# Adding neighbouring pairs of squares a second time on VectorE, for seven of the ten norm sums of a diffusion trunk on eight cores

## The chip, the cores and the metric

One Trainium2 chip, eight cores, each running the same program on its own share of the batch; no core writes to another. The metric is device microseconds of the slowest core. The profile pages name the engines PE (TensorE), PEld (its weight loads), DVE (VectorE), ACT (ScalarE), POOL (GpSimd) and SP (SyncE).

## What is computed

Two layers of a hybrid trunk on two groups of data: sixteen prompts of 256 tokens (cores 0 to 3) and four samples of 1024 tokens (cores 4 to 7), so that each core has 1024 tokens of 1024 channels. Each layer normalises its input, projects it for four token mixers, projects back with a gated residual, normalises again and runs a SwiGLU FFN with a gated residual. One last norm follows. Cut to what matters here:

```python
def _rms_norm(x, g):
    xf = x.astype(F32)
    y = xf * lax.rsqrt(jnp.mean(xf * xf, axis=-1, keepdims=True) + EPS)
    return (y * g.astype(F32)).astype(x.dtype)

def _layer(x, mod, s0, rotate, ...):
    h = _rms_norm(x, g_norm1) * (1.0 + sc1) + sh1
    proj = h @ w_in
    ...
    x = x + ga1 * (jnp.concatenate([ya, yb, yc, yd], axis=-1) @ w_out)
    h = _rms_norm(x, g_norm2) * (1.0 + sc2) + sh2
    gt, up = jnp.split(h @ w_ffn_in, 2, axis=-1)
    x = x + ga2 * ((jax.nn.silu(gt) * up) @ w_ffn_out)
    return x, s_new
```

The change concerns the mean of the squares over the 1024 channels.

## The kernel before

The activations lie transposed: channels on the 128 partitions, in eight tiles (kt 0 to 7), tokens along the free side, in two halves of 512. Weights stream through a ring of four slots in SBUF (`wring`), loaded by GpSimd's queue (line 1399) in a fixed order; a slot is loaded again once TensorE has used what it holds. PSUM's eight banks are four rings: `big` (three tiles, for all projections), `duo` and `turn` (two each) and `solo` (one, which the norm sums use). Every engine's order of work is written out by hand, and engines wait for each other through semaphores alone.

A norm sum is named (l, w, half): layer, first or second norm of the layer, half of the tokens. There are ten: four in each of the layers 0 and 1, and (2,0,0) and (2,0,1), the two halves of the last norm. Each goes like this:

- ScalarE squares each of the eight channel tiles into `sqb`, as bf16 (`act_sq`, line 811), once the tile's residual is there.
- VectorE adds each odd tile to the even tile ahead of it (`dve_pairs`, line 1093): four additions of 128x512, into `sqb[:, kt]` with kt 0, 2, 4 and 6.
- TensorE multiplies a matrix of 1/1024 with each of the four results, adding in PSUM (`pe_stats`, line 447). The product sums over the partitions and leaves the mean of the squares in every partition. It waits for each pair by itself.
- ScalarE makes the reciprocal root of it, by a logarithm and an exponential (`act_rs`, lines 820 and 823; line 815 brings the table in ahead).
- VectorE scales the activations by it (`dve_scale`, line 1103) and ScalarE shifts them into `hT` (`act_shift`, line 829), the right side of the following projections (`pe_project`, line 458). Those called with `fine` wait for `hT` tile by tile. The last norm ends in `dve_final` (line 1109) and the output transfers.

Where the ten stand in TensorE's order:

- (0,0,0) and (0,0,1): at the start, and in the head projections of layer 0 (`pe_heads`, `H1_AT`).
- (0,1,0) and (1,1,0): in the output projection (`pe_out_proj`, line 737), second half of the tokens, behind its third column tile (ct 2). On VectorE the pairs for kt 0 and 2 stand behind the residual (line 1315) of ct 0 of that half, those for kt 4 and 6 behind ct 1 (`dve_out_proj`). The residuals of ct 3 to 7 follow, with two scalings each behind 3 to 6.
- (0,1,1) and (1,1,1): in the FFN (`pe_ffn`) behind the first gate and up projection. Its pairs stand on VectorE behind all eight residuals, with the second step of a modulation (lines 1078 and 1080) behind them. ScalarE makes the last four of its squares, then the first SiLU (line 1032), then the root, then the second SiLU. A gate tile in PSUM becomes free when its SiLU has read it, an up tile when VectorE's product with it (line 1324) has.
- (1,0,0) and (2,0,0): in the FFN's second product (line 772), behind the first of the eight column tiles of the second half. Their pairs follow the residuals of the first half, kt 0 behind ct 3, kt 2 behind ct 5, kt 4 and 6 behind ct 7 (`dve_ffn`).
- (1,0,1): in the head projections of layer 1, behind the first (u 0). Its pairs stand behind the residuals of ct 6 and 7 of the FFN, and behind them on VectorE come the two multiplications of each head projection by the rope tables (lines 1127 and 1128), with two scalings of this norm behind each of the first four. TensorE combines the two with lines 465 and 466, one unit later.
- (2,0,1): the last thing that TensorE does.

`sq_done` counts the squares, `sq_pair` the pairs. All additions go into `sqb` in place.

Of the kernel before, what the change touches and what calls it, by code (L numbers as in the profile page):

```python
# [9 lines left out]
ALU = mybir.AluOpType  # L10
# [13 lines left out]
FFN_MODS_AT = (12, 15, 19, 23, 27, 31, 35)  # L24
FFN_H1 = {1: (0, 1), 2: (2, 3, 4), 3: (5, 6, 7)}
H1_AT = (3, 0)
UNITS = [(s, h, half) for half in range(2) for s in range(2) for h in range(4)]
LN_KS = math.log(0.125)
NSLOT = 4
# [203 lines left out]
def _emit(counts, final):  # L233
# [12 lines left out]
    with contextlib.ExitStack() as st:  # L246
        prog = Prog(nc, st, counts, final)
# [19 lines left out]
        ones_bf = T("ones_bf", [128, 128], BF16)  # L267
# [5 lines left out]
        sqb = T("sqb", [128, 8, 512], BF16)  # L273
# [113 lines left out]
        lg128_done = Sig(prog, "lg128_done")  # L387
        mask_done = Sig(prog, "mask_done")
        sq_pair = Sig(prog, "sq_pair")
        n_done = Sig(prog, "n_done")  # L390
        modA_done = Sig(prog, "modA_done")
        mod_done = Sig(prog, "mod_done")
# [49 lines left out]

        def pe_stats(e, l, w, half):
            pst = solo.take(e, 'stats', l, w, half)
            for kt in range(0, 8, 2):
                e.wait_ge(sq_pair.sem, sq_pair.at(l, w, half, kt))
                ins = e.matmul(pst[:], lhsT=ones_bf[:], rhs=sqb[:, kt, :], start=(kt == 0), stop=(kt == 6))  # L447
            ins.then_inc(solo.full.mark('stats', l, w, half), 1)

        def pe_project(e, wv_kt, l, w, half, *key, fine=False):  # L450
# [10 lines left out]
        def pe_rope(e, l, u):  # L461
            s, h, half = UNITS[u]
            e.wait_ge(big.by_dve.sem, big.by_dve.at('qk', l, s, h, half))
            ps2 = duo.take(e, 'rope', l, u)
            e.matmul(ps2[:], lhsT=ident, rhs=raw[:, 0, u % 2, :], start=True, stop=False)  # L465
            e.matmul(ps2[:], lhsT=Pm, rhs=raw[:, 1, u % 2, :], start=False, stop=True).then_inc(duo.full.mark('rope', l, u), 1)  # L466

        def pe_heads(e, l):

            for u, (s, h, half) in enumerate(UNITS):  # L470
                name = ('rk', l) if s == 0 else ('rq', l)
                if half == 0 and h == 0:
                    e.wait_ge(*w_here(name))
                wv = wview(name)
                pe_project(e, lambda kt: wv[:, kt, h, :], l, 0, half, 'qk', l, s, h, half, fine=(s == 0 and h == 0))
                if u == 0:
                    e.wait_ge(rope_in.sem, rope_in.at())
                if u > 0:
                    pe_rope(e, l, u - 1)
                if u == H1_AT[l]:  # L480
                    pe_stats(e, l, 0, 1)
                if l == 0 and u in (10, 13):
                    pe_mod(e, l, 4 + (u - 10) // 3)
# [341 lines left out]
        def act_shift(e, l, w, half, kt):  # L825
            if half == 0 and kt == 0:
                e.wait_ge(mod_done.sem, mod_done.at(l, 6 * w + 1))
            e.wait_ge(n_done.sem, n_done.at(l, w, half, kt))
            e.activation(out=hT[:, kt, HS[half]], in_=ntmp[:, kt % 4, :], func=AF.Identity,  # L829
                         bias=mod_l[l][:, 24 * w + kt:24 * w + kt + 1], scale=1.0).then_inc(h_done.mark(l, w, half, kt), 1)  # L830
# [16 lines left out]
        def act_heads(e, l):  # L847
            for u, (s, h, half) in enumerate(UNITS):
                if u == H1_AT[l]:
                    if l == 0:  # L850
                        for kt in range(8):
                            act_sq(e, 0, 0, 1, kt)
                    act_rs(e, l, 0, 1)
                e.wait_ge(duo.full.sem, duo.full.at('rope', l, u))
                e.activation(out=QK[:, s, h, HS[half]], in_=duo.of('rope', l, u)[:], func=AF.Copy).then_inc(  # L855
                    duo.by_act.mark('rope', l, u), 1)
                if H1_AT[l] <= u < H1_AT[l] + 4:
                    for kt in (2 * (u - H1_AT[l]), 2 * (u - H1_AT[l]) + 1):
                        act_shift(e, l, 0, 1, kt)
# [229 lines left out]
        def dve_pairs(e, l, w, half, *kts):  # L1089

            for kt in kts:
                e.wait_ge(sq_done.sem, sq_done.at(l, w, half, kt + 1))
                e.tensor_tensor(out=sqb[:, kt, :], in0=sqb[:, kt, :], in1=sqb[:, kt + 1, :], op=ALU.add).then_inc(  # L1093
                    sq_pair.mark(l, w, half, kt), 1)

        def dve_scale(e, l, w, half, kt):

            if kt == 0:
                e.wait_ge(modA_done.sem, modA_done.at(l, w))
                e.wait_ge(rs_done.sem, rs_done.at(l, w, half))  # L1100
            if half or kt >= 4:
                e.wait_ge(h_done.sem, h_done.at(l, w, half - (kt < 4), (kt - 4) % 8))
            e.scalar_tensor_tensor(out=ntmp[:, kt % 4, :], in0=xT[:, kt, HS[half]], scalar=modA_l[l][:, 8 * w + kt:8 * w + kt + 1],  # L1103
                                   in1=rs_n[:, half, :], op0=ALU.mult, op1=ALU.mult).then_inc(n_done.mark(l, w, half, kt), 1)
# [17 lines left out]
        def dve_heads(e, l):  # L1122
            e.wait_ge(cs_in.sem, cs_in.at(l))
            for u, (s, h, half) in enumerate(UNITS):
                pst = big.of('qk', l, s, h, half)
                e.wait_ge(big.full.sem, big.full.at('qk', l, s, h, half))
                e.tensor_tensor(out=raw[:, 0, u % 2, :], in0=pst[:], in1=cosT[:, HS[half]], op=ALU.mult)  # L1127
                e.tensor_tensor(out=raw[:, 1, u % 2, :], in0=pst[:], in1=sinP[:, HS[half]], op=ALU.mult).then_inc(
                    big.by_dve.mark('qk', l, s, h, half), 1)
                if u == H1_AT[l] and l == 0:  # L1130
                    dve_pairs(e, 0, 0, 1, 0, 2, 4, 6)
                if H1_AT[l] <= u < H1_AT[l] + 4:
                    for kt in (2 * (u - H1_AT[l]), 2 * (u - H1_AT[l]) + 1):
                        dve_scale(e, l, 0, 1, kt)
                if l == 0 and u in (10, 13):
                    dve_mod_fin(e, l, 4 + (u - 10) // 3)
# [351 lines left out]
def build_program():  # L1488
    counts = {}
    _emit(counts, final=False)  # L1490
    return _emit(counts, final=True)
# [175 lines left out]
```

## Time and profile before

| | |
|---|---|
| time of the kernel, median of 3 runs | 854.17 us (854.07, 854.17 and 856.15) |
| profiled execution, span of the slowest core (core 3) | 849.7 us |
| spans of the eight cores in it | 843.0 to 849.7 us |
| median less that span | 4.5 us |
| TensorE busy | 773.5 us, 5184 products |
| VectorE busy | 343.9 us, 577 instructions |
| ScalarE busy | 311.0 us, 529 instructions |
| granted TensorE clock, mean | 0.989 of full speed |

The profiled execution is given by its span, from the first to the last instruction of a core; the times of the runs also hold what lies around it. Times in the rows are microseconds from the start of the span, durations of one instruction in the groups nanoseconds. A product of 128x512 is shown with 379 ns, but products are pipelined: the distance from start to start says what one occupies.

### The profile page before, as it was taken

Reading aid. Unit: us, or ns where it says so; the run is one execution under the profiler, and the core shown is the slowest. Engines: PE = TensorE matmul, PEld = TensorE weight load, DVE = VectorE, ACT = ScalarE, POOL = GpSimd, SP = SyncE. Lnnn points to the kernel's source line nnn. Section 1 sums busy time; section 2 is a strip of 40 time slices with the busy share of each in tenths; the row PEclk is TensorE's granted clock in tenths of the full one; section 3 lists DMA queues with packets and bytes.
Section 4 is the critical chain, followed back from the end, with each engine's and each line's share of the span. In section 5 each row is a group of like instructions: output and inputs, shape, how many; then the busy total and the mean of one; then the engine's idle time right before and its main releaser. Section 6 shows DMA issues by size and latency. Waiting matters only on the chain.

```text
span 849.7 us, 14200 instructions; the slowest of 8 cores (843.0 to 849.7 us)
## 1 busy us (share of the span) xinstructions
PE 773.5 (91%) x5184; PEld 358.3 (42%) x5184; DVE 343.9 (40%) x577; ACT 311.0 (37%) x529; POOL 111.2 (13%) x140
## 2 busy tenths in 40 slices
PE   1158999889999999999999999989999999999994
PEld 0023445534444444444444444544444444444441
DVE  3256465766722222231146646675641111211143
ACT  3236345666911111131134336587831111111211
POOL 1010170410110101101110052310110000001110
PEclk9998999999999999999999999999999999999998
DMA  7999595786849998569999263676549353329993
GB/s 183 154 228 154 81 159 116 131 140 130 128 81 150 160 160 140 92 116 140 152 148 154 39 116 62 122 132 111 78 85 178 60 97 58 61 42 153 152 197 133
DMA packets 33538, 105.68 MB, mean 124 GB/s; under 512 B 2240, under 2 KB 2752, under 8 KB 33216
## 3 DMA queue, kind: packets, MB, share of 16 engines
q0 software_dynamic: 27712, 92.22, 66.0%
q1 hardware_dynamic: 5760, 12.55, 4.3%
q8 instruction: 45, 0.74, 0.3%
q14 instruction: 21, 0.17, 0.1%
HBM read 191.72 MB, written 5.24 MB: 232 GB/s over the span
## 4 chain that ended last, share of the span: by engine, by line
PE 82%; DMA 7%; DVE 3%; issue 3%; ACT 3%; POOL 1%; SPq 0%; DVEq 0%; ACTq 0%; POOLq 0%
PE ps L458 48%; PE ps L772 18%; PE ps L737 5%; DMA wring<-w_rk 4%; PE ps L511 3%; DMA xT_sb<-xT 2%; DMA wring<-w_ada 1%; PE ps L584 1%; PE ps L439 1%; PE ps L465 1%; PE ps L466 1%; PE ps L447 1%; DVE ntmp L1103 1%; ACT sqb L811 1%; DVE xT_sb L1109 1%
## 5 line engine op out<-in xcount | busy, mean ns | idle before, releaser
L458 PE MATMUL ps<-hT,wring 128*128 128x512 bf16 x1984 | 447.2, 382 | 9.4 <-DMA wring<-w_rk 7.5
L458 PEld LDWEIGHTS ps<-hT,wring 128*128 128x128 bf16 x1984 | 192.3, 98 | 246.0 <-issue 22.5
L772 PE MATMUL ps<-arena,wring 128*128 128x512 bf16 x704 | 152.6, 379 | 0.0
L1324 DVE TENSOR_TENSOR arena<-ps,arena 128x512 bf16<-128x512 f32 x88 | 60.8, 691 | 226.5 <-PE ps L458 223.6
L1032 ACT ACTIVATE arena<-ps 128x512 f32<-128x512 f32 x88 | 52.6, 597 | 232.2 <-PE ps L458 232.2
L772 PEld LDWEIGHTS ps<-arena,wring 128*128 128x128 bf16 x704 | 68.9, 98 | 83.0
L1315 DVE SCALAR_TENSOR_TENSOR xT_sb<-ps,mod,xT_sb 128x512 f32<-128x512 f32 x64 | 48.0, 750 | 129.6 <-PE ps L772 109.9
L811 ACT ACTIVATE sqb<-xT_sb 128x512 bf16<-128x512 f32 x80 | 47.1, 622 | 119.3 <-DVE xT_sb L1315 110.1
L737 PE MATMUL ps<-yTm,wring 128*128 128x512 bf16 x256 | 57.9, 379 | 1.1 <-ACT yTm L970 0.9
L439 PE MATMUL ps<-wring,silu_c 128*32 128x128 bf16 x768 | 16.9, 235 | 42.7 <-DMA wring<-w_ada 39.5
L829 ACT ACTIVATE hT<-ntmp,mod 128x512 bf16<-128x512 f32 x64 | 43.0, 712 | 30.5 <-DVE ntmp L1103 30.1
L1399 POOL DMA_DIRECT2D wring<-w_ffi x22 | 15.7, 714 | 277.9 <-PE ps L439 210.3
L1103 DVE SCALAR_TENSOR_TENSOR ntmp<-xT_sb,modA,rs_n 128x512 f32<-128x512 f32 x64 | 44.6, 746 | 7.2 <-ACT rs_n L823 7.2
L1399 POOL DMA_DIRECT2D wring<-w_ffo x32 | 22.9, 715 | 175.8 <-PE ps L772 98.6
L737 PEld LDWEIGHTS ps<-yTm,wring 128*128 128x128 bf16 x256 | 24.7, 97 | 31.2 <-issue 1.7
L855 ACT ACTIVATE arena<-ps 128x512 bf16<-128x512 f32 x32 | 19.1, 597 | 50.4 <-PE ps L466 50.4
L439 PEld LDWEIGHTS ps<-wring,silu_c 128*32 128x32 bf16 x768 | 12.5, 103 | 50.5 <-issue 50.3
L1127 DVE TENSOR_TENSOR arena<-ps,arena 128x512 bf16<-128x512 f32 x32 | 22.1, 690 | 25.2 <-PE ps L458 25.1
L511 PE MATMUL ps<-wring,hT 128*128 128x512 bf16 x128 | 29.3, 379 | 0.1
L1399 POOL DMA_DIRECT2D wring<-w_ada x24 | 17.3, 723 | 87.7 <-PE ps L458 33.5
L1255 DVE TENSOR_TENSOR arena<-ps,dmaskT 128x512 bf16<-128x512 f32 x32 | 20.6, 685 | 13.2 <-PE ps L567 13.1
L1093 DVE TENSOR_TENSOR sqb<-sqb 128x512 bf16<-128x512 bf16 x40 | 16.1, 420 | 19.6 <-ACT sqb L811 19.6
(136 smaller groups left out, 539.3 us busy)
## 6 DMA issues: line engine op xcount, KB each, us to landing
wring<-w_ada POOLq DMA_DIRECT2D x24, 1024.0 KB, 15.5
wring<-w_ffi POOLq DMA_DIRECT2D x22, 1024.0 KB, 10.7
wring<-w_ffo POOLq DMA_DIRECT2D x32, 704.0 KB, 8.6
wring<-w_dg POOLq DMA_DIRECT2D x4, 1088.0 KB, 13.9
xT_sb<-xT SPq DMA_DIRECT2D x16, 256.0 KB, 10.5
wring<-w_wo POOLq DMA_DIRECT2D x4, 1024.0 KB, 10.5
yT<-xT_sb SPq DMA_DIRECT2D x16, 256.0 KB, 4.1
wring<-w_rk POOLq DMA_DIRECT2D x2, 1024.0 KB, 20.9
```

The source lines that it names most:

```text
L439: ins = e.matmul(prow[g * 32:(g + 1) * 32, 0:128].rearrange("p (q j) -> p q j", q=4), lhsT=silu_c[:, kt, :], rhs=wv[:, kt, :, g, :], start ...
L458: ins = e.matmul(pst[:], lhsT=wv_kt(kt), rhs=hT[:, kt, HS[half]], start=(kt == 0), stop=(kt == 7))
L511: ins = e.matmul(pst[:], lhsT=hT[:, kt, c * 128:(c + 1) * 128], rhs=wv[:, kt, :], start=(kt == 0), stop=(kt == 7))
L737: ins = e.matmul(pst[:], lhsT=wv[ct // 4][:, kt, (ct % 4) * 128:(ct % 4 + 1) * 128], rhs=yT[:, kt, HS[half]], start=(kt == 0), stop=(kt == 7))
L772: ins = e.matmul(pst[:], lhsT=wv[:, j, :], rhs=act[:, j, HS[half]], start=(j == 0), stop=(j == 21))
L811: e.activation(out=sqb[:, kt, :], in_=xT[:, kt, HS[half]], func=AF.Square).then_inc(sq_done.mark(l, w, half, kt), 1)
L829: e.activation(out=hT[:, kt, HS[half]], in_=ntmp[:, kt % 4, :], func=AF.Identity, bias=mod_l[l][:, 24 * w + kt:24 * w + kt + 1], scale=1.0 ...
L1032: e.activation(out=sgt[:, n % 2, :], in_=big.of('G', l, j, half)[:], func=AF.Silu).then_inc(big.by_act.mark('G', l, j, half), 1)
L1103: e.scalar_tensor_tensor(out=ntmp[:, kt % 4, :], in0=xT[:, kt, HS[half]], scalar=modA_l[l][:, 8 * w + kt:8 * w + kt + 1], in1=rs_n[:, half ...
L1315: e.scalar_tensor_tensor(out=xT[:, ct, HS[half]], in0=pst[:], scalar=mod_l[l][:, gate + ct:gate + ct + 1], in1=xT[:, ct, HS[half]], op0=AL ...
L1324: e.tensor_tensor(out=act[:, j, HS[half]], in0=big.of('Up', l, j, half)[:], in1=sgt[:, n % 2, :], op=ALU.mult).then_inc(big.by_dve.mark('U ...
L1399: e.dma_start(out=wring[:, slot_of[i], 0:n], in_=d_w[name[0]][_chunk_row(name)], max_dma_last_dim=8192).then_inc(slot_in[slot_of[i]].mark( ...
```

## The change

For the sums in `FOURS`, VectorE adds the result of the pair at kt 2 to that at kt 0, and the result at kt 6 to that at kt 4, each directly behind the later of its two pairs and behind a wait for it. TensorE multiplies the two results in place of the four, and waits for `sq_four` in place of `sq_pair`. The other three sums are as before. No transfer and no ScalarE instruction changes. The sums of four squares are rounded to bf16 once more.

```diff
+FOURS = ((0, 1, 0), (0, 1, 1), (1, 0, 0), (1, 0, 1), (1, 1, 0), (1, 1, 1), (2, 0, 0))
...
+        sq_four = Sig(prog, "sq_four")
...
         def pe_stats(e, l, w, half):
             pst = solo.take(e, 'stats', l, w, half)
-            for kt in range(0, 8, 2):
-                e.wait_ge(sq_pair.sem, sq_pair.at(l, w, half, kt))
-                ins = e.matmul(pst[:], lhsT=ones_bf[:], rhs=sqb[:, kt, :], start=(kt == 0), stop=(kt == 6))
+            if (l, w, half) in FOURS:
+                for kt in (0, 4):
+                    e.wait_ge(sq_four.sem, sq_four.at(l, w, half, kt))
+                    ins = e.matmul(pst[:], lhsT=ones_bf[:], rhs=sqb[:, kt, :], start=(kt == 0), stop=(kt == 4))
+            else:
+                for kt in range(0, 8, 2):
+                    e.wait_ge(sq_pair.sem, sq_pair.at(l, w, half, kt))
+                    ins = e.matmul(pst[:], lhsT=ones_bf[:], rhs=sqb[:, kt, :], start=(kt == 0), stop=(kt == 6))
             ins.then_inc(solo.full.mark('stats', l, w, half), 1)
...
                 e.wait_ge(sq_done.sem, sq_done.at(l, w, half, kt + 1))
                 e.tensor_tensor(out=sqb[:, kt, :], in0=sqb[:, kt, :], in1=sqb[:, kt + 1, :], op=ALU.add).then_inc(
                     sq_pair.mark(l, w, half, kt), 1)
+                if (l, w, half) in FOURS and kt in (2, 6):
+                    e.wait_ge(sq_pair.sem, sq_pair.at(l, w, half, kt))
+                    e.tensor_tensor(out=sqb[:, kt - 2, :], in0=sqb[:, kt - 2, :], in1=sqb[:, kt, :], op=ALU.add).then_inc(
+                        sq_four.mark(l, w, half, kt - 2), 1)
```

## Rows read from the trace of the kernel before

**Rows 1.** The page: span, busy times by engine, and the chain that ended last.
```profile
span 849.7 us, 14200 instructions; the slowest of 8 cores (843.0 to 849.7 us)
PE 773.5 (91%) x5184; PEld 358.3 (42%) x5184; DVE 343.9 (40%) x577; ACT 311.0 (37%) x529; POOL 111.2 (13%) x140
PE 82%; DMA 7%; DVE 3%; issue 3%; ACT 3%; POOL 1%; SPq 0%; DVEq 0%; ACTq 0%; POOLq 0%
```

**Rows 2.** One line's instructions, lines 1093 and 447: count, min/median/max ns.
```profile
L1093 DVE TENSOR_TENSOR sqb<-sqb x40: 413/419/427, 9.7 to 838.8; 128x512 bf16<-128x512 bf16 x40
L447 PE MATMUL ps<-sqb,ones_bf x40: 376/379/607, 18.3 to 839.3; 128*128 128x512 bf16 x40
```

**Rows 3.** Timeline around (0,1,0): start, us, instruction, [idle before it, releaser].
```profile
204.35 0.75 DVE L1093 TENSOR_TENSOR sqb<-sqb 128x512 bf16<-128x512 bf16 x2
205.41 0.75 DVE L1315 SCALAR_TENSOR_TENSOR xT_sb<-ps,mod,xT_sb 128x512 f32<-128x512 f32 x1 [0.31 <-PE ps L737]
206.08 0.75 DVE L1093 TENSOR_TENSOR sqb<-sqb 128x512 bf16<-128x512 bf16 x2
...
206.87 1.03 PE L447 MATMUL ps<-sqb,ones_bf 128*128 128x512 bf16 x4
```

**Rows 4.** Timeline around (0,1,1) and behind it.
```profile
220.74 1.03 PE L447 MATMUL ps<-sqb,ones_bf 128*128 128x512 bf16 x4
220.74 0.43 DVE L1093 TENSOR_TENSOR sqb<-sqb 128x512 bf16<-128x512 bf16 x1 [0.61 <-ACT sqb L811]
...
221.60 3.62 PE L458 MATMUL ps<-hT,wring 128*128 128x512 bf16 x16
...
225.57 0.81 PE L458 MATMUL ps<-hT,wring 128*128 128x512 bf16 x3 [0.35 <-DMA wring<-w_ffi]
```

**Rows 5.** Timeline of VectorE: line 1167 needs what line 1157 writes.
```profile
128.77 0.42 DVE L1157 TENSOR_TENSOR arena<-arena,sdec 128x256 f32<-128x256 f32 x1
129.30 0.42 DVE L1167 TENSOR_TENSOR yTm<-arena,ps 128x256 f32<-128x256 f32 x1
```

**Rows 6.** Timeline around (2,0,1): a pair and the product that waits for it.
```profile
837.81 0.42 DVE L1093 TENSOR_TENSOR sqb<-sqb 128x512 bf16<-128x512 bf16 x1
...
838.37 0.38 PE L447 MATMUL ps<-sqb,ones_bf 128*128 128x512 bf16 x1 [0.91 <-DVE sqb L1093]
```

**Rows 7.** Timeline around (1,0,0).
```profile
416.47 0.43 DVE L1093 TENSOR_TENSOR sqb<-sqb 128x512 bf16<-128x512 bf16 x1 [0.49 <-ACT sqb L811]
...
419.37 1.03 PE L447 MATMUL ps<-sqb,ones_bf 128*128 128x512 bf16 x4
```

**Rows 8.** Timeline of TensorE: the products of (1,1,0), (1,1,1) and (2,0,0).
```profile
595.49 1.03 PE L447 MATMUL ps<-sqb,ones_bf 128*128 128x512 bf16 x4
...
609.29 1.03 PE L447 MATMUL ps<-sqb,ones_bf 128*128 128x512 bf16 x4
...
802.77 1.03 PE L447 MATMUL ps<-sqb,ones_bf 128*128 128x512 bf16 x4
```

**Rows 9.** Waits for ScalarE's SiLU: core 1 (total, times, longest), then core 3's timeline.
```profile
PE ps L458 <- ACT arena L1032: 1.0, 2, 0.5
...
616.06 4.26 PE L458 MATMUL ps<-hT,wring 128*128 128x512 bf16 x19 [0.54 <-ACT arena L1032]
```

**Rows 10.** Timeline around (1,0,1), layer 1's head projections.
```profile
455.20 1.12 PE L447 MATMUL ps<-sqb,ones_bf 128*128 128x512 bf16 x4
455.38 0.42 DVE L1093 TENSOR_TENSOR sqb<-sqb 128x512 bf16<-128x512 bf16 x1 [0.55 <-ACT sqb L811]
...
457.91 1.41 DVE L1103 SCALAR_TENSOR_TENSOR ntmp<-xT_sb,modA,rs_n 128x512 f32<-128x512 f32 x2 [0.70 <-ACT rs_n L823]
...
460.77 0.38 PE L465 MATMUL ps<-arena,spbf_sb 128*128 128x512 bf16 x1 [0.55 <-DVE arena L1128]
```

**Rows 11.** Busy time (count) of PE, PEld, DVE, ACT, POOL by stretch; clock, DMA share, GB/s.
```profile
60.00:74.00 14.00, 9.81 (x31) 3.34 (x30) 7.16 (x13) 7.29 (x15) 0.22 (x1) 0.76 1.01 145
445.00:475.00 30.00, 28.84 (x132) 12.35 (x130) 18.25 (x30) 13.49 (x23) 1.91 (x3) 1.00 0.69 115
```

## The prediction

> **What bounds the kernel now.** I read the page first: its line of busy times, and the chain that ended last [rows 1]. TensorE is busy 773.5 of 849.7 us and is 82% of that chain, VectorE 344 us and 3%. So a product taken off TensorE is worth its time only where TensorE is the one that is late, and an addition put on VectorE costs only where TensorE stands behind it. The groups by line say what is traded: 40 pair additions at line 1093 (419 ns each) and 40 products at line 447 [rows 2]. The rest of the argument is local, so I read the timeline around each of the seven changed norm sums. The reader is to see in each: when TensorE arrives at its first product, when VectorE starts the last pair, and what stands behind both.
>
> **Price of one product.** Four in a row start at 220.74 and the next instruction starts at 221.60 [rows 4]: 0.86 us for four, 0.215 us each. The 379 ns in the groups is the length of one in a pipeline, not what it occupies. 14 products go (7 sums times 2): at most 14 x 0.215 = 3.0 us, 0.35% of 854.17. About 0.3% (2.56 us) is what a measurement of this kernel can tell from no change, so even the whole gain barely passes it.
>
> **Price of one addition.** The new one must wait for the pair just before it. The row nearest to that is line 1167, which needs the result of line 1157: 1157 starts at 128.77, takes 0.42, and 1167 starts at 129.30 [rows 5]. So 0.53 from start to start, then 0.42 of its own: its result stands 0.53 us later than the pair's. Two pairs that need nothing of each other take 0.75 together, 0.33 apart [rows 3]. Once the last sum ends, TensorE's product starts 0.14 later: the pair from 837.81 ends at 838.23, its product starts at 838.37 [rows 6]. So a last pair that starts at t lets the last product start at t + 0.42 + 0.14 = t + 0.56 now, and at t + 0.53 + 0.56 = t + 1.09 after. The bounds: nothing added, if the second addition runs beside the pair, and 0.53. I take 0.53, since the row has the same kind of dependence on the same engine.
>
> The Trainium skill, VectorE: DVE Perf Modes, section "The DRAIN you can't avoid", says that a semaphore between chained VectorE operations costs nothing extra. By that a dependent addition would start 0.33 after its pair like an independent one, and the sum below would come out 0.6 us lower. The 0.53 of the trace decides against it.
>
> **The seven sums.** Of the ten, (0,0,0), (0,0,1) and (2,0,1) stay as they are; the first changed one starts after 200 us, so nothing ahead of it moves.
>
> (1,0,0) and (2,0,0), inside the last products of each FFN. The last pair starts at 416.47 and TensorE arrives at 419.37, 2.9 us later [rows 7]. VectorE is idle between, so the addition (done by 417.4) is hidden by that gap; if the gap were gone it would cost up to 0.53. (2,0,0) has the same picture, with its products at 802.77 [rows 8]. Gain: 2 x 0.43 = **-0.86 us**.
>
> (0,1,0) and (1,1,0), inside the output projection. TensorE arrives at 206.87, just behind the pairs that start at 206.08 [rows 3]. After: the pairs at 204.35 and 204.68, the new addition 205.21 to 205.63. VectorE's residual of line 1315, which started at 205.41, starts some 0.14 later; it hides the rest in the 0.31 it had been idle. Then the pairs at 206.22 and 206.55, the second new addition 207.08 to 207.50, the second product at 207.65 and the next instruction at 207.87. Before it was 206.87 + 0.86 = 207.73. So the two products saved are eaten by a wait of 0.57: +0.14 each, and (1,1,0), whose products are at 595.49 [rows 8], has the same distances. What stands behind the second addition on VectorE is the next residual, 0.28 later; it frees a PSUM tile that TensorE wants only three column tiles later, so nobody waits. ScalarE's logarithm comes 0.14 later too. **+0.28 us**. Bounds for each: -0.43 if the addition were free, +0.14.
>
> (0,1,1) and (1,1,1), behind the first two projections of the FFN. TensorE arrives at 220.74, and the last pair starts at that same moment, held by ScalarE's squares [rows 4]. Second product at 220.74 + 1.09 = 221.83, next instruction at 222.05 in place of 221.60: TensorE leaves 0.45 later. But it stands soon anyway: 0.35 on a weight transfer at 225.57 [rows 4], and what that leaves behind ScalarE's SiLU (line 1032), for which core 1 waits 0.5 at each of the two places, with no transfer in the way [rows 9]. At 616.06 it is 0.54 [rows 9]. That chain on ScalarE (squares, two table loads, root, SiLU) doesn't hang on these products: they end 1 us or more before its logarithm is reached. So the delay goes into the standing wait: **0**. If that cover were gone: +0.45 and, with a pair that starts 0.08 after TensorE's arrival at 609.29 [rows 8], about +0.50. VectorE's two modulation steps behind the addition move by the same, into idle time.
>
> (1,0,1), in the head projections of the second layer. TensorE arrives at 455.20, the last pair starts at 455.38 [rows 10]. The last product starts now at 455.94 and after at 456.47: TensorE has one product in place of three to wait with, and leaves 0.53 later. Here nothing takes it back. VectorE's rope multiplications and its scaling by the root (line 1103, at 457.91) follow in one string, and TensorE already waits for it: 0.55 at 460.77, then 0.20 three times more. Root, scaling, multiplications and TensorE all move: **+0.53 us**. Bounds: 0 to +0.53.
>
> **Sum**: -0.86 + 0.28 + 0 + 0.53 = -0.05 us. The sum is made on an execution of 849.7 us span, 4.5 below the median of the runs; what lies around the span is not touched, so I put the difference on the median: 854.17 - 0.05 = **854.1 us**.
>
> **Rivals.** *All 14 products pay*: TensorE is 82% of the chain, and in (1,0,0) and (2,0,0) the saving is clean. That gives 854.17 - 3.0 = 851.2. Against it: five of the seven have the last pair within 0.8 us of TensorE's arrival. Chance 0.05.
>
> *The second addition is nearly free*: it starts 0.33 behind its pair, like an independent one [rows 3], or less. With (0,1,0) and (1,1,0) at -0.06 each and (1,0,1) at +0.33: -0.65, 853.5; wholly free, -1.72, 852.4. Against it the row of 0.53. Chance 0.10. (The Trainium skill's page VectorE: DVE Perf Modes, in the section named above, has the rule behind this case.)
>
> *The cover fails*: the 0.45 and 0.50 at the two second halves are not taken back, because the SiLU chain is late by the same. +0.9, 855.1. For it: VectorE is a link before that chain. Against it: its work moves only behind the last pair. Chance 0.10.
>
> *The clock falls* (the slower side): with (1,0,1) TensorE has more idle time, in pieces, just as a stage starts that waits for VectorE. In the stretch from 60 to 74 us it is busy 9.81 of 14 us and the granted clock is 0.76 of full speed [rows 11]; between the levels of 2.4 and 1.2 GHz that is 6.7 us at the lower, or 3.4 us lost. The same from 455 on would give 854.1 + 3.4 = 857.5. It decides as soon as there is one such fall, in any stage. Against it: from 445 to 475 TensorE is busy 28.84 of 30 us with a granted clock of 1.00 [rows 11], and would be still at about 28.4. Chance 0.03.
>
> **How the numbers follow.** The forecast has 0.72. The range goes from 852.9 (part of the free addition) to 855.4 (the cover failing, and 0.3 for the spread of the runs, one of which lay 2 us above the others). Faster by over 0.3% is the first rival alone, 0.05; slower the last and 0.01 for the spread of the runs, 0.04; within 0.3% the rest, 0.91.
>
> **What would show it.** Line 447 with 26 products, line 1093 with 40 and a new line with 14 additions of about 419 ns. At (1,0,0) and (2,0,0) two products in a row and no wait. At the other five one wait of TensorE on VectorE of 0.5 to 1.1 us, about 4 us in all. At the start of the FFN the standing waits of 0.35 and 0.54 nearly gone. In the second layer the wait at line 465 as before, all moved. It is wrong if new additions start under 0.45 us behind their pair, if the waits on ScalarE at the start of the FFN stay whole, or if the granted clock is below 0.98 in any of these stretches.

## The result and the profile after

The changed kernel takes 857.42 us (median of 20 runs) against 854.08 us for the kernel before on the same chip (20 runs). The ratio, which leaves disturbed runs out while the medians hold them, is 1.0034 with a 95% interval of 1.0021 to 1.0048, or about +2.9 us on 854.17. Ratios, not medians, carry what follows. The 0.34% is above the 0.3% named as what a measurement can tell. Its interval reaches down to 0.21%, but not to zero. And the time is outside the predicted range of 852.9 to 855.4. The prediction was wrong.

Page of the changed kernel, the lines that answer to [rows 1]:

```profile
span 854.7 us, 14186 instructions; the slowest of 8 cores (843.7 to 854.7 us)
...
PE 773.3 (90%) x5170; PEld 357.6 (42%) x5170; DVE 349.6 (41%) x591; ACT 311.6 (36%) x529; POOL 110.3 (13%) x140
...
q8 instruction: 45, 0.74, 0.4%
...
PE 81%; DMA 7%; DVE 4%; issue 4%; ACT 2%; POOL 0%; SPq 0%; DVEq 0%; ACTq 0%; POOLq 0%
```

14 products fewer, 14 additions more, and the span of the profiled execution is 5.0 us longer (849.7 before). No engine's busy time explains it: TensorE's fell by 0.2 us. In the chain, "issue" (time in which an engine waited for nothing that the profile shows) has gone from 3% to 4%. That isn't the answer either. To one more digit it is 2.9% before and 3.6% after, and it is 3.4% in kept, an experiment below that loses nothing. The cause is among such idle times, but the page's sum of them doesn't show it.

First the places where the change was made. Timeline of the changed kernel, core 3, around (0,1,0), (0,1,1), (1,0,0) and (1,0,1), to be held against [rows 3, 4, 7, 10]. Line 1100 is the pair, 1104 the new addition, 450 the product, 744 the output projection, 779 the FFN's second product, 465 the projections:

```profile
208.26 0.42 DVE L1104 TENSOR_TENSOR sqb<-sqb 128x512 bf16<-128x512 bf16 x1
...
209.26 0.75 DVE L1100 TENSOR_TENSOR sqb<-sqb 128x512 bf16<-128x512 bf16 x2
...
209.92 0.38 PE L450 MATMUL ps<-sqb,ones_bf 128*128 128x512 bf16 x1
210.12 0.42 DVE L1104 TENSOR_TENSOR sqb<-sqb 128x512 bf16<-128x512 bf16 x1
...
210.69 0.38 PE L450 MATMUL ps<-sqb,ones_bf 128*128 128x512 bf16 x1 [0.39 <-DVE sqb L1104]
...
223.84 0.38 PE L450 MATMUL ps<-sqb,ones_bf 128*128 128x512 bf16 x1
223.93 0.43 DVE L1100 TENSOR_TENSOR sqb<-sqb 128x512 bf16<-128x512 bf16 x1 [0.61 <-ACT sqb L818]
224.46 0.43 DVE L1104 TENSOR_TENSOR sqb<-sqb 128x512 bf16<-128x512 bf16 x1
...
225.03 0.38 PE L450 MATMUL ps<-sqb,ones_bf 128*128 128x512 bf16 x1 [0.81 <-DVE sqb L1104]
...
419.62 0.42 DVE L1104 TENSOR_TENSOR sqb<-sqb 128x512 bf16<-128x512 bf16 x1
...
422.00 0.59 PE L450 MATMUL ps<-sqb,ones_bf 128*128 128x512 bf16 x2
...
457.57 0.43 DVE L1100 TENSOR_TENSOR sqb<-sqb 128x512 bf16<-128x512 bf16 x1 [0.55 <-ACT sqb L818]
458.10 0.42 DVE L1104 TENSOR_TENSOR sqb<-sqb 128x512 bf16<-128x512 bf16 x1
...
458.67 0.38 PE L450 MATMUL ps<-sqb,ones_bf 128*128 128x512 bf16 x1 [0.90 <-DVE sqb L1104]
```

- A new addition starts 0.53 behind the pair it needs (223.93 to 224.46, 457.57 to 458.10), as forecast.
- (1,0,0): the addition is done at 420.04, TensorE arrives at 422.00 and makes both products without a wait.
- The other five sums have one wait each. The waits of that core for line 1104 are 3.3 us in all (0.4 to 0.9 each); the forecast said about 4 (0.5 to 1.1 each).
- (1,0,1): the last product starts 1.10 behind the last pair; the forecast said 1.09.

So all of the local picture came out. Two stretches measure it, each as the mean over the eight cores of the difference in the trace, after less before. From the first output projection to the end of (1,0,1)'s sum it is 269.95 - 269.68 = **+0.27 us** (the forecast's terms for that stretch: +0.14 + 0 - 0.43 + 0.53 = +0.24). From the second output projection to the end it is 265.07 - 265.32 = **-0.25 us** (forecast +0.14 + 0 - 0.43 = -0.29). What became slower lies in neither stretch, but in the head projections and the attention of layer 1 (its second layer): 119.06 against 117.73 us in the mean, 120.5 against 118.4 on the slowest core. There the change did nothing at all. A single execution says little of such a difference: among the nine profiles of this document whose instructions stand there as they did before, that of the kernel before is the shortest, and they go from 117.7 to 118.8 us in the mean. The seven others go from 118.2 to 120.7. (The stretch ahead of the first output projection is 1.7 us longer too, but its code is unchanged, and eight profiles of the same code spread from 183.7 to 185.7.)

The waits in 500 to 600 us, TensorE of core 1 of the changed kernel (total, times, longest):

```profile
PE ps L591 <- issue: 2.8, 1, 2.8
PE ps L614 <- issue: 0.8, 1, 0.8
```

and its timeline at that place:

```profile
543.61 2.08 PE L591 MATMUL ps<-arena,wring 128*32 128x256 bf16 x68
...
546.07 0.85 PE L591 MATMUL ps<-arena,wring 128*32 128x256 bf16 x24
...
549.76 0.52 PE L591 MATMUL ps<-arena,wring 128*32 128x256 bf16 x12 [2.84 <-issue]
```

Line 591 is line 584 of the kernel before: the taps of the convolution, runs of small products with weights of 128 by 32. The kernel before, core 3, same place:

```profile
539.79 2.08 PE L584 MATMUL ps<-arena,wring 128*32 128x256 bf16 x68
...
542.25 1.18 PE L584 MATMUL ps<-arena,wring 128*32 128x256 bf16 x36
...
543.83 1.08 PE L584 MATMUL ps<-arena,wring 128*32 128x256 bf16 x32
```

36 products in one string before; after, 24, then 2.84 us in which TensorE stands in the middle of the string with no semaphore to wait for, then the other 12.

**Counting to the place.** The trace has every weight load, product and semaphore wait of TensorE in order. Each removed product is three of them (load, wait, product): six per changed sum, 24 ahead of this attention stage, 42 in all. I numbered the records in order, from 1, with seven more of the program's start and end that are none of these. (Cores 0 and 6 lack some records in these two profiles.) The idle times of TensorE without a releaser, in the two attention stages, of the cores whose records are complete:

```
kernel   instruction  mod 256  line   idle before it, us (cores 1, 3, 5, 7, 2, 4)
before      1980        188    taps       1.10 0.83 0.82 1.37 0.28 -
before      2237        189    read_out   0.91 0.36 0.91 0.37 0.84 0.56
before      8380        188    read_out   0.63 1.18 0.63 0.36 -    -
after       1980        188    taps       0.55 0.83 0.77 1.58 0.27 -
after       2237        189    read_out   0.91 0.64 0.64 2.28 0.56 0.58
after       7612        188    read_out   0.76 -    -    -    -    -
after       7868        188    taps       2.84 1.04 -    1.06 1.06 1.87
after       8381        189    line 694   -    -    0.75 -    -    -
```

Where several cores stop, they stop at the same instruction, and all of these are 188 or 189 modulo 256. The row of queue q8 above says what comes in such pieces: 45 packets of kind "instruction" with 0.74 MB, 16,384 bytes each; TensorE's 11,492 loads, products and waits before are 44.9 times 256. Two of the kernels below have 232 and 256 instructions more (shift and pad256), and their pages have one packet more, 46. TensorE's program arrives in blocks of 256 instructions, and where a block isn't there yet, TensorE stands. (The Trainium skill, Runtime: NRT & Kernel Launch, section "Instruction fetch mechanics", says that instruction memory is refilled in blocks of 16 KiB, or 256 instructions; the trace agrees. It also says that crossing a boundary is "mostly hidden". Most crossings here are: of about 264 on the six cores before, 15 show a stop of 0.27 us or more. The others cost up to 2.84 us in this table, and there the measurement decides.)

The packets of that queue bear it out. Fetches of a block, and when TensorE goes on at the next block start:

```
kernel, core   packet           TensorE goes on   packet start to there   idle
before  3      540.00-540.90        542.60              2.60               none
after   3      544.17-545.40        546.89              2.71               1.04
after   1      547.49-548.42        549.76              2.27               2.84
shift   3      546.09-547.00        548.47              2.38               3.93
```

In each idle case of this table TensorE resumes 2.3 to 2.7 us behind the start of the packet. Over all sixteen profiles there are 224 stops of more than 0.25 us at a block start. In 212 of them TensorE resumes 2.2 to 2.8 us behind the start of the last packet, in the other twelve up to 4.0 us behind it. How late the packet comes differs. In the kernel before (the table's first row) it starts when TensorE has some 170 instructions of the block still ahead of it. In the changed kernel on core 1 it starts at 547.49, 0.57 us after TensorE has finished the block and stands (546.92). In shift, an experiment below, it starts 1.55 us after that.

Removing 24 instructions moved this block start from a place where it was covered into the middle of the taps, where on core 1 the 256 instructions from 7612, at 542.82, to 7868 are through at 546.92 (549.76 - 2.84), in 4.1 us. That was the theory. The rivals were that something of the additions or the shortened sums costs after all, and that the clock falls.

### The profile page after: what moved, and what is told of

It is laid out like the page before. It is cut to its first block, busy times and chain, and to the rows that moved or that the text cites. A ratio compares the mean times of both kernels' runs of the same rounds, so it can differ in the third digit from the quotient of the medians.

```text
span 854.7 us, 14186 instructions; the slowest of 8 cores (843.7 to 854.7 us)
## 1 busy us (share of the span) xinstructions
PE 773.3 (90%) x5170; PEld 357.6 (42%) x5170; DVE 349.6 (41%) x591; ACT 311.6 (36%) x529; POOL 110.3 (13%) x140
## 4 chain that ended last, share of the span: by engine, by line
PE 81%; DMA 7%; DVE 4%; issue 4%; ACT 2%; POOL 0%; SPq 0%; DVEq 0%; ACTq 0%; POOLq 0%
PE ps L465 49%; PE ps L779 18%; DMA wring<-w_rk 4%; PE ps L518 3%; PE ps L744 3%; PE ps L591 2%; DMA xT_sb<-xT 2%; DMA wring<-w_ada 2%; PE ps L441 1%; DVE ntmp L1114 1%; ACT sqb L818 1%; PE ps L472 1%; PE ps L473 1%; DVE xT_sb L1326 1%; PE ps L614 1%
```

## The experiments

All are compared with the kernel before on the same chip. *Place* is by how many instructions TensorE's stream is moved against before at layer 1's attention, modulo 256; *idle* the time that TensorE stood without a releaser at block starts between 520 and 580 us in the profiled execution, mean and largest of six cores. It comes from one execution of each kernel, while a ratio is over many.

```
label        ratio   95%               place   idle mean/max, us
(before)     -       -                   0      0.47 / 1.18
(the change) 1.0034  1.0021 - 1.0048   -24      1.56 / 3.60
kept         1.0003  0.9994 - 1.0011     0      0.18 / 0.63
shift        1.0027  1.0013 - 1.0040   -24      3.23 / 5.25
late3        0.9991  0.9981 - 1.0001     0      0.22 / 1.18
vec          0.9994  0.9985 - 1.0003     0      0.23 / 0.63
first4       1.0039  1.0019 - 1.0059   -24      1.21 / 1.59
tens         1.0016  1.0002 - 1.0029   -24      2.02 / 4.69
two_kept     0.9995  0.9985 - 1.0005     0      0.55 / 1.18
pad128       1.0066  1.0043 - 1.0089  +128      3.38 / 4.97
pad256       1.0004  0.9993 - 1.0015     0      0.33 / 1.46
after24      1.0004  0.9986 - 1.0022     0      0.26 / 0.91
pad64        1.0019  1.0009 - 1.0029   +64      0.93 / 1.37
pad192       1.0011  0.9998 - 1.0024   -64      2.79 / 4.60
placed       0.9996  0.9985 - 1.0007     0      0.13 / 0.63
placed_two   0.9981  0.9969 - 0.9994     0      0.28 / 0.63
```

**kept**: the change, with the instructions put back. In each changed sum two products of one column, each with its load and a wait, stand ahead of the two real ones; TensorE's stream has its old length everywhere.

```diff
             if (l, w, half) in FOURS:
+                for kt in (0, 2):
+                    e.wait_ge(sq_pair.sem, sq_pair.at(l, w, half, kt))
+                    e.matmul(pst[:, 0:1], lhsT=ones_bf[:], rhs=ones_bf[:, 0:1], start=True, stop=True)
                 for kt in (0, 4):
```

> The kernel after, with two products of one column added ahead of the two real ones in each of the seven changed sums, each with its own wait for a pair, so that TensorE's stream has as many instructions ahead of every later stage as in the kernel before. The one-column products go into the tile that the real ones then overwrite. Theory A (the 16 KB blocks of TensorE's instructions end at other products: in both traces the idle times of TensorE that nothing explains end at instruction 188 or 189 of a block of 256): the idle time of 1.0 to 2.8 us at line 591 of the second layer goes, those at instruction 8380 come back, and the time is that of the kernel before within 1 us, 854 to 855. Theory B (VectorE's additions cost more than the timeline around them shows): the time stays at 857, 3 us above. Theory C (the difference lies in the transfers of the first 200 us and has nothing to do with the change): the time is anywhere from 854 to 858, and the part from 456 us to the end is as long as in the kernel after.

853.78 against 853.95 us: the loss is gone, with every addition and every shortened sum still there. The interval (0.9994 to 1.0011) doesn't meet that of the change (1.0021 to 1.0048).

**shift**: the kernel before, untouched but for 116 one-column products ahead of TensorE's first modulation. These are 232 instructions, 24 short of a block.

```diff
             e.wait_ge(const_set.sem, const_set.at())
+            for _ in range(116):
+                e.matmul(ps[7][:, 0:1], lhsT=ones_bf[:], rhs=ones_bf[:, 0:1], start=True, stop=True)
```

> The kernel before, with 116 products of one column at the very start, where TensorE waits 17 us for the first weights: 232 instructions, so that from there on every product stands 24 instructions (256 less 232) earlier in its block, as the products of the second layer's attention do in the kernel after. No sum is changed and VectorE has nothing added. Theory A: in the second layer TensorE stands idle at the taps (line 584) at instruction 188 of a block, by 1.0 to 2.8 us on most cores, and the time is 1 to 3 us above the kernel before; the first layer moves too, by an amount that only its own profile can tell. Theory B: no change, 854. Theory C: no change.

856.75 against 853.95 us, without any part of the change. Its timeline, core 3:

```profile
543.68 0.85 PE L584 MATMUL ps<-arena,wring 128*32 128x256 bf16 x24
...
548.47 0.52 PE L584 MATMUL ps<-arena,wring 128*32 128x256 bf16 x12 [3.94 <-issue]
```

The string of 36 breaks behind the same 24 products as in the changed kernel. In kept (core 3) it is whole:

```profile
544.67 1.37 PE L594 MATMUL ps<-arena,wring 128*32 128x256 bf16 x36
...
546.30 1.08 PE L594 MATMUL ps<-arena,wring 128*32 128x256 bf16 x32
```

**late3**: the change for the last three sums alone, behind layer 1's attention, so that the place is 0 there.

```diff
-FOURS = ((0, 1, 0), (0, 1, 1), (1, 0, 0), (1, 0, 1), (1, 1, 0), (1, 1, 1), (2, 0, 0))
+FOURS = ((1, 1, 0), (1, 1, 1), (2, 0, 0))
```

> The change for the last three sums alone: (1,1,0), (1,1,1) and (2,0,0). TensorE's stream is that of the kernel before up to 595 us. Theory A: no idle time at the taps of the second layer, +0.14 at (1,1,0), 0 at (1,1,1), -0.43 at (2,0,0): 854 within 0.5 us. Theory B: three sevenths of the 3 us, +1.3, 855.4. Theory C: no change that is not noise.

853.50 against 853.95 us, no loss.

**vec**: VectorE's 14 additions alone, into the odd tile between them; TensorE multiplies four as before. ScalarE's squares of the other half wait until the tile is free.

```diff
+                if (l, w, half) in FOURS and kt in (2, 6):
+                    e.wait_ge(sq_pair.sem, sq_pair.at(l, w, half, kt))
+                    e.tensor_tensor(out=sqb[:, kt - 1, :], in0=sqb[:, kt - 2, :], in1=sqb[:, kt, :], op=ALU.add).then_inc(
+                        sq_four.mark(l, w, half, kt - 2), 1)
```

> The kernel before on TensorE, with the 14 additions on VectorE: the sum of two pairs goes into the odd tile between them, which nothing reads, and TensorE still multiplies all four pairs. ScalarE's squares of the second half wait for the addition too. Theory A: no more than +0.3 us, since no product is moved in TensorE's stream and VectorE has idle time at each place; 854.1 to 854.5. Theory B: all of the 3 us, 857. Theory C: no change.

853.37 against 853.95 us: the additions on VectorE cost nothing that can be told.

**first4**: the change for the first four sums alone, the counterpart of late3: `FOURS` is `((0, 1, 0), (0, 1, 1), (1, 0, 0), (1, 0, 1))`.

> The change for the first four sums alone: (0,1,0), (0,1,1), (1,0,0) and (1,0,1). All 24 instructions that move the second layer's attention in TensorE's stream are gone, as in the kernel after; the last three sums are as before. Theory A (the blocks of TensorE's instructions): idle time at the taps of the second layer at instruction 7868 on most cores, and nearly all of the difference, 2 to 3.5 us above the kernel before: 856 to 857.5. Theory B (VectorE's additions): four sevenths of it, but that one has already fallen with the additions alone at 853.4. Theory C (noise of the transfers): 854.

856.39 against 854.37 us, the whole loss, with only 24 instructions gone. Of the seven sums it is these four that matter, and the local terms give only +0.24 for them.

**tens**: TensorE's half alone. No addition; the seven sums multiply the pairs at 2 and 6 and leave out the pairs at 0 and 4, so that their mean lacks half of the channels.

```diff
-                for kt in (0, 4):
-                    e.wait_ge(sq_four.sem, sq_four.at(l, w, half, kt))
-                    ins = e.matmul(pst[:], lhsT=ones_bf[:], rhs=sqb[:, kt, :], start=(kt == 0), stop=(kt == 4))
+                for kt in (2, 6):
+                    e.wait_ge(sq_pair.sem, sq_pair.at(l, w, half, kt))
+                    ins = e.matmul(pst[:], lhsT=ones_bf[:], rhs=sqb[:, kt, :], start=(kt == 2), stop=(kt == 6))
```

> TensorE's half of the change alone: in the seven sums only the pairs of kt 2 and 6 are multiplied, the pairs of kt 0 and 4 are left out of the sum, and VectorE adds nothing more. TensorE's stream is as long as in the kernel after. No product waits for a second addition, so by the timelines the two products saved count at (0,1,0), (1,1,0), (1,0,0) and (2,0,0), 4 x 0.43 = 1.7 us; at (0,1,1) and (1,1,1) they end in the wait for ScalarE's SiLU and at (1,0,1) in that for VectorE. Theory A: -1.7 and the idle time of the blocks, +2 to +3.5, together 854 to 856. If the blocks cost nothing: 852.3. If all 14 products counted: 851.

856.14 against 854.37 us. Less work on TensorE, nothing added on any engine, and slower. The two local stretches gain 0.8 us each in the trace (268.90 and 264.52 us), so the saving of the products is real, and what the moved block starts cost takes more than that.

**two_kept**: only the two clean sums, `FOURS = ((1, 0, 0), (2, 0, 0))`, with kept's two one-column products.

> The change where the timeline gives it a clean gain, (1,0,0) and (2,0,0), with the two products of one column in each, so that the length of TensorE's stream is that of the kernel before. Theory A: -0.86, and some 0.1 for the one-column products: 853.2, and no idle time at the taps of the second layer.

854.71 us, ratio 0.9995: a gain of 0.4 us within an interval of twice that, where 0.8 was expected. Not told from nothing.

**pad128, pad64, pad192, pad256**: the kernel before with 64, 32, 96 and 128 one-column products where shift has 116: half, a quarter and three quarters of a block, and a whole one as the control.

> The kernel before with 64 products of one column at the start: every later product stands 128 instructions, half a block, later in its block. No sum is changed. Theory A: the time changes, by 1 us or more either way, by where the ends of the blocks now fall among the small products of the two attention stages; which way can't be said from the profiles so far. If blocks don't matter: 854 within 0.7.

> The kernel before with 32 products of one column at the start: a quarter of a block later. Theory A: another time than 854, by where the ends of the blocks fall; with 24 earlier (+2.3) and 128 later (+5.6) slower, a place that is better than the one before is possible, 851 to 858. If only the number of blocks counted: 854.

> The kernel before with 96 products of one column at the start: three quarters of a block later, or 64 instructions earlier. Theory A: another time than 854, 851 to 860. Together with the others it gives the time at five places of the block.

> The kernel before with 128 products of one column at the start, 256 instructions: a whole block, so every later product stands at the same place in its block as before. This is the control for the padded kernels. Theory A (where a product stands in its block): the time of the kernel before, 853.5 to 855, no idle time at the taps of the second layer. If it is the padding itself that costs, by its time at the start or by the clock: above 857, as with 116 products (856.8) and 64 products (861.4).

128 products, a whole block, cost nothing that can be told (1.0004, 0.9993 to 1.0015); 64, half of them, cost 0.66%, the most of any run. So neither the padding's own time nor its being there costs, only where it puts the block starts. pad128, timeline of core 3, two strings of taps that break at instructions 7869 and 8124 (189 and 188 modulo 256):

```profile
542.38 1.07 PE L584 MATMUL ps<-arena,wring 128*32 128x256 bf16 x30
...
544.72 1.29 PE L584 MATMUL ps<-arena,wring 128*32 128x256 bf16 x38 [1.27 <-issue]
...
547.84 1.07 PE L584 MATMUL ps<-arena,wring 128*32 128x256 bf16 x31
...
552.61 0.37 PE L584 MATMUL ps<-arena,wring 128*32 128x256 bf16 x1 [3.70 <-issue]
```

The size doesn't follow the idle time of one profile closely. pad192 has 2.79 us of it in layer 1 and little loss: 1.0011, with an interval that includes 1. Why is open: counted in the same way, its stops in layer 0 (125 to 185 us) are 1.22 us in the mean against 1.39 before, so nothing there makes up for it. The paddings move layer 0's attention too, and in pad64 the stops there are 3.03 us. So its loss can't be put on layer 1 alone.

**after24**: the change, whole, with 12 one-column products at the start. These 24 instructions put layer 1's attention back to its old place.

> The kernel after, unchanged in its sums, with 12 products of one column at the start: the 24 instructions that the first four sums took out are put back, ahead of everything. The second layer's attention stands in its blocks as in the kernel before; the first layer's stands 24 instructions later than in either. Theory A: no idle time at the taps of the second layer; the time is below that of the kernel after by 2 to 3 us, 854 to 855.5, but for what the first layer's own blocks do. If the change's local waits were the cause: 857.

856.13 against 855.75 us, ratio 1.0004. With 1.0034 for the change alone (on another chip), this is the closest pair: 12 products at the start of the program, and the loss can no longer be told. The interval is wide (0.9986 to 1.0022), and kept is the firmer of the two.

**placed, placed_two**: an attempt to place both attention stages. 96 products at the start move layer 0's attention by 192, and 64 waits on a semaphore fulfilled long before, in layer 0's FFN, put layer 1's back to 0. placed has nothing else; placed_two also has the change of two_kept.

```diff
             e.wait_ge(const_set.sem, const_set.at())
+            for _ in range(96):
+                e.matmul(ps[7][:, 0:1], lhsT=ones_bf[:], rhs=ones_bf[:, 0:1], start=True, stop=True)
...
+                        if l == 0 and half == 0 and j % 2 and j < 16:
+                            e.wait_ge(const_set.sem, const_set.at())
```

> The kernel before with two kinds of filling in TensorE's stream and no change to any sum: 96 products of one column at the start, 192 instructions, which set the first layer's attention at the place where the kernel with 96 of them had 0.04 us of idle time at the starts of blocks between 125 and 185 us (2.3 in the kernel before); and 64 waits that are long fulfilled, one ahead of every second product of the first half of the first layer's last product, which bring the second layer's attention back to the place of the kernel before (256 in all). Theory A: the idle time at block starts is small in both layers, 0 to 0.5 us each, and the kernel is faster than the one before by up to 2 us, less what the transfer of w_ada at 175 us takes back: 852 to 854 beside 854.2. If the first layer's idle time is hidden by that transfer: no change. If placing doesn't carry over from one kernel to another: 854 to 858.

> The same filling, and the change at (1,0,0) and (2,0,0) alone, with two one-column products in each of the two. Theory A: the time of the kernel with the filling alone less 0.8: 851 to 853.5.

placed gave nothing that can be told (0.9996), and its trace says why: the stops in layer 0 are 1.41 us in the mean against 1.39 before, so the placing failed there. The 2.3 us and the 0.04 us of the expectation were not the same thing. The 2.3 (2.29) has a wait for VectorE in it that stands at instruction 2493 by chance and is no stop of this kind, 0.86 to 0.96 us on each core. Core 3 before:

```profile
167.03 0.63 PE L439 MATMUL ps<-wring,silu_c 128*32 128x128 bf16 x32 [0.96 <-DVE arena L1255]
```

The 0.04 counts instructions 188 and 189 alone and leaves out the one stop that the padding brings, at line 633 (instruction 2751, 191 modulo 256), which is 0.1 to 2.9 us in placed. placed_two, 854.54 against 855.85 us, or 0.9981, is the only version whose interval lies below 1, some 1.6 us. By the ratios it is ahead of both kernels, but 0.2% is less than the 0.3% named above, it is one interval of fifteen, and it overlaps those of placed and two_kept. So whether it is a gain, and from what, stays open.

**The pattern over all runs**: the eight kernels whose blocks start in layer 1's attention where they did before lie from 0.9981 to 1.0004; the seven moved ones, the change among them, from 1.0011 to 1.0066 (six of the seven intervals lie above 1, that of pad192 doesn't).

**The clock** as a rival: windows of the changed kernel, core 3, columns as in [rows 11] (TensorE's busy time stands behind the length, the granted clock third from the end),

```profile
445.00:475.00 30.00, 27.94 (x128) 11.91 (x126) 18.48 (x31) 12.92 (x22) 1.98 (x3) 1.00 0.77 127
540.00:575.00 35.00, 29.98 (x504) 16.70 (x493) 25.94 (x44) 23.09 (x35) 9.40 (x11) 0.95 0.67 115
```

and the second window in kept, core 5:

```profile
540.00:575.00 35.00, 31.14 (x324) 14.45 (x317) 23.55 (x41) 26.62 (x42) 7.42 (x10) 0.95 0.82 151
```

From 445 on, where the rival had put it, the clock stays at 1.00. A clock of 0.95 over 35 us, one piece of 3.5 us at the lower level of 1.2 GHz or 1.75 us lost, does show in the attention stage: on four cores of the changed kernel, but also on five cores of kept, which loses nothing. The profile of the kernel before has 1.00 on all eight. So such a fall doesn't by itself tell the kernels apart. Over all the runs behind its ratio, shift has a granted clock of 0.9895 in the mean of the cores against 0.9896 before, and is 2.3 us slower all the same. Whether a part of the loss passes through the clock is taken up below.

## Why the prediction was wrong, point by point

- **What bounds the kernel**: right as far as it goes. But "the rest of the argument is local" is where the failed step begins. The page before had "issue" with 3% in the chain [rows 1], as much as VectorE, and the prediction passed over it. On core 3 of that execution 2.4 of these 25 us were stops at three block starts, the longest 1.18 us ahead of line 607 in layer 1.
- **Price of one product and of one addition**: right. The two local stretches of tens gained 0.8 us each, 1.6 in all, where the products alone were expected to give 1.7. The addition starts 0.53 behind its pair. (By the Trainium skill, VectorE: DVE Perf Modes, section "The DRAIN you can't avoid", the semaphore between the two costs nothing extra. This trace has 0.53 with the wait, and 0.33 for two additions that need nothing of each other [rows 3], so the measurement decides. Whether the 0.20 between them come from the wait or from the dependence isn't separated here.)
- **(1,0,0) and (2,0,0), -0.86**: right, -0.43 each on all cores.
- **(0,1,0) and (1,1,0), +0.28**: right, +0.12 each on the six cores with complete records.
- **(0,1,1) and (1,1,1), 0**: right. TensorE leaves 0.5 to 0.6 later and has it back within 6 us, but for 0.08 at most. The standing waits of [rows 4, 9] are gone: behind the sum the products of line 465 run without a stop, here core 1 at layer 1.

```profile
615.97 0.38 PE L450 MATMUL ps<-sqb,ones_bf 128*128 128x512 bf16 x1 [0.81 <-DVE sqb L1104]
616.22 6.15 PE L465 MATMUL ps<-hT,wring 128*128 128x512 bf16 x27
```

- **(1,0,1), +0.53**: right, 0.50 to 0.56 on the eight cores.
- **The step that failed is the sum, -0.05 us**. It was made of the places where the change is, on the ground that what lies elsewhere is not touched. It had no term for TensorE's own instruction stream: 24 instructions fewer ahead of layer 1's attention, and so a block start among the taps. That term is about +2.9 us, the whole of the ratio's difference (in kept, late3 and after24 it can't be told from nothing; shift, which has it and nothing of the change, is at +2.3 us by its ratio, and first4, with four sums, at +3.3).
- **The slower rival** had the right sign, with a chance of 0.03, and the wrong mechanism: the clock didn't fall where it was put. **The cover fails** and **all 14 products pay** didn't happen. The range had its upper end at 855.4 since the only unknown cost in it was that cover. None of the three signs of being wrong that the prediction named came true (0.53 between pair and addition, no wait for the SiLU, a clock of 1.00 at the seven sums on cores 1 and 3): all three look at places where the change is.

What stays open. What starts the fetch of a block isn't seen: in the rows above the packets start from some 170 instructions ahead of the block's end to 1.55 us after TensorE has reached it, and why they are late in the taps was not settled. Nor is it split how 1.1 us more idle time in the mean become 2.9 us of the whole. Three things bear on it.

First, the slowest core sets the time, and the largest idle time of a core went from 1.18 to 3.60 us. The runs behind the ratios show the same: against the kernel before, shift takes 2.3 us more, but the mean of its eight cores' spans only 0.7 more; first4 3.2 and 1.3; pad128 5.6 and 2.0.

Second, a part can go through the clock. What the slowest core lacks of the full clock, times its span, is what it lost to the clock. Over the same runs this is 10.6 us before, 10.7 in kept and 11.0 in shift. On another chip it is 10.1 us before, 12.6 in first4 and 14.1 in pad128. So the clock can hold little of shift's loss, but more than half of first4's and pad128's. Whether it falls because of the stops was not tried.

Third, a stop there also makes TensorE free its weight slot later, as on core 3, where the wait for w_ada at 567.48 is now 2.36 us:

```profile
567.48 0.80 PE L441 MATMUL ps<-wring,silu_c 128*32 128x128 bf16 x32 [2.36 <-DMA wring<-w_ada]
```

At that place core 3 had waited 0.97 for VectorE before. This last point was argued from the traces and not tried by itself.

## What to carry to other kernels

A change that adds or removes instructions on TensorE moves all of the later block starts of its program, and in this long unrolled kernel with strings of small products that alone cost up to 0.66%; no placing of them gave a gain that can be told. Whether it holds for the other engines no run here shows. Before a change of a fraction of a per cent is called good or bad, look for "issue" idle times inside strings of one line, count the instructions up to them modulo 256, and time the old kernel with as many instructions added at the start as the change moves, with a whole block as the control. If the padding alone reproduces the difference, judge the change with the stream's length kept.

## What the runs showed of the hardware

- TensorE's instructions come in 45 packets of 16,384 bytes for 11,492 instructions (records) of the program, and in 46 with 232 or 256 instructions more. A block start among the small products of the attention stages stopped TensorE for up to 4.3 us (pad192), in the kernels before and after at instruction 188 or 189 modulo 256, in pad64, pad192, placed and placed_two also at 190 or 191. Most block starts (249 of about 264 before) show no stop of 0.27 us or more.
- After such a stop TensorE went on 2.2 to 2.8 us behind the start of the last packet in 212 of 224 cases, up to 4.0 in the rest. Half of these packets took less than 0.95 us, the longest 2.6.
- One-column products with their loads are nearly free where TensorE has time: 128 of them at the start gave 1.0004 (0.9993 to 1.0015).
- A VectorE addition of 128x512 in bf16 that needs the result of the one before it starts 0.53 us behind it, an independent one 0.33 [rows 3].
